# Last weight slots of both FFNs and of mixer one's output taken tile by tile, with the norms of early tiles beside them

**Profiler page.** The page is one execution under the profiler, slowest core; times in us unless marked ns, Lnnn a source line. Parts: engine busy times, 40 slices in busy tenths (PEclk is TensorE's granted clock), DMA queues, the critical chain, the costliest instruction groups (busy, mean ns, idle before and its releaser), DMA issues. The chain is left out here.

```text
span 3056.5 us, 37419 instructions
## 1 busy us (share of the span) xinstructions
PE 2836.2 (93%) x14079; PEld 2400.9 (79%) x14079; DVE 2007.1 (66%) x3467; ACT 1066.7 (35%) x1564; POOL 923.4 (30%) x614
## 2 busy tenths in 40 slices
PE   7999979987899799997986799999999999999998
PEld 6888868855577688886854689998889999898776
DVE  6754345377622774335454369989589898998887
ACT  3222232242522422223235234555533333333333
POOL 0000000041410000000004235766777777775320
PEclk9999989978899899998997899999999999999999
DMA  8763313101132674431200124656888988888995
GB/s 283 262 225 104 110 42 104 57 1 37 42 89 70 218 249 144 84 117 67 66 20 31 70 81 152 203 181 185 303 330 326 333 315 327 311 327 313 343 352 190
DMA packets 305617, 539.96 MB, mean 177 GB/s; under 512 B 19016, under 2 KB 199596, under 8 KB 287660
## 3 DMA queue, kind: packets, MB, share of 16 engines
q1 hardware_dynamic: 211792, 375.07, 35.6%
q0 software_dynamic: 36864, 134.23, 12.1%
q10 hardware_dynamic: 56796, 28.45, 3.6%
HBM read 498.88 MB, written 38.82 MB: 176 GB/s over the span
## 5 line engine op out<-in xcount | busy, mean ns | idle before, releaser
L173 PE MATMUL ps<-query_h_hi,expert_u_hi 128*128 128x384 f32 (+1 forms) x1152 | 399.9, 347 | 1.9 <-PEq L626 0.9
L173 PE MATMUL ps<-query_h_lo,expert_u_hi 128*128 128x384 f32 (+1 forms) x1152 | 395.8, 344 | 0.0
L2124 POOL TENSOR_TENSOR expert_u_lo<-feat,expert_u_hi 128x1024 fp32r<-128x1024 f32 x142 | 349.7, 2464 | 127.2 <-ACT expert_u_hi L2385 125.8
L173 PE MATMUL ps<-expert_v_hi,expert_w_hi 128*128 128x512 f32 x768 | 303.1, 395 | 10.1 <-DVE expert_w_lo L2292 7.5
L173 PE MATMUL ps<-expert_v_hi,expert_w_lo 128*128 128x512 f32 x768 | 301.3, 392 | 0.0
L173 PE MATMUL ps<-expert_v_lo,expert_w_hi 128*128 128x512 f32 x768 | 301.0, 392 | 0.0
L2297 DVE TENSOR_TENSOR expert_v_lo<-peer_s,expert_v_hi 128x1024 fp32r<-128x1024 f32 x128 | 206.7, 1615 | 123.4 <-ACT expert_v_hi L2393 122.9
L173 PE MATMUL ps<-ffn_h_hi,ffn_w_hi 128*128 128x512 f32 x704 | 279.4, 397 | 7.6 <-PEq L338 2.8
L173 PE MATMUL ps<-ffn_h_lo,ffn_w_hi 128*128 128x512 f32 x704 | 276.0, 392 | 0.0
L173 PE MATMUL ps<-ffn_h_hi,ffn_w_lo 128*128 128x512 f32 x704 | 276.0, 392 | 0.0
L222 DVE TENSOR_TENSOR ffn_w_lo<-ffn_w_raw,ffn_w_hi 128x2048 fp32r<-128x2048 f32 x65 | 148.8, 2290 | 150.4 <-ACT ffn_w_hi L218 150.4
(11 more groups left out here) (472 smaller groups left out, 6426.3 us busy)
## 6 DMA issues: line engine op xcount, KB each, us to landing
feat<-in_expert_u_blocks SPq DMA_DIRECT2D x64, 1024.0 KB
peer_s<-in_expert_v_blocks SPq DMA_DIRECT2D x64, 1024.0 KB
gate_rows<-expert_gates SPq DMA_DIRECT2D x31, 768.0 KB
ffn_w_raw<-in_w_gate SPq DMA_DIRECT2D x44, 512.0 KB, 6.9
ffn_w_raw<-in_w_up SPq DMA_DIRECT2D x44, 512.0 KB, 7.9
ffn_w_raw<-in_w_down SPq DMA_DIRECT2D x22, 1024.0 KB, 4.9
gate_rows<-in_w_mod SPq DMA_DIRECT2D x21, 1024.0 KB, 7.0
gate_rows<-in_w_ada SPq DMA_DIRECT2D x18, 1024.0 KB, 5.7
```

The costliest lines, as they stand in the source:

```text
L173: return nc.tensor.matmul(out, lhsT, rhs, start=start, stop=stop, skip_group_check=True)
L2124: nc.gpsimd.tensor_tensor(u_lo[:, n % 2, :, :], u_raw[:, n // 2 % 2, n % 2, :, :], u_hi[:, n % 2, :, :], ALU.subtract).then_inc(u_lo_done, 1)
```

**Timings so far.**

- median of 3 runs: 3057.12 us (3055.87 to 3059.47)
- the profiled execution's own time: 3058.29 us
- its span in the profile: 3056.5 us
- mean granted TensorE clock: 0.959
- PE busy: 2836.2 us (93%)
- DVE busy: 2007.1 us (66%)
- ACT busy: 1066.7 us (35%)
- POOL busy: 923.4 us (30%)

**Reference program.**

```python
h = rms_norm(x, g_pre_ffn1) * (1 + sc1) + sh1
x = x + 0.5 * gt1 * rms_norm(swiglu(h, w_gate1, w_up1, w_down1), g_post_ffn1)
u = rms_norm(x, g_pre_mix) * (1 + sc2) + sh2
y = hybrid_mixer(u, ...)                      # ends with z @ w_o
x = x + gt2 * rms_norm(y, g_post_mix)
h = rms_norm(x, g_pre_ffn2) * (1 + sc3) + sh3
x = x + 0.5 * gt3 * rms_norm(swiglu(h, w_gate2, w_up2, w_down2), g_post_ffn2)
# then the second block: rms_norm(x, g_norm1) * (1 + sc) + sh, its mixer, its experts
```

**Change tried.** In each FFN's second half the last two down slots go together: banks 0 to 3 (tiles 0 and 1) take first one slot and then the other, and banks 4 to 7 take both slots bank by bank. The output product of mixer one does the same with its last two slots. The post-norm, gate and sum of tiles 0 to 2 and the next norm and scaling of tiles 0 and 1 move into those stages (`PostNorm`); a new stage, `stage_norm_close`, does what remains for tiles 2 and 3, then the transposes and the first products as before. The first weight slot of the next part is loaded at the end of the part before into half of `feat`, and the second at the start of `stage_norm_close`; the FFN's second slot is split at the start of the FFN's main stage.

The modulation sums over partitions become rows: a column of ones in a 32-wide stationary operand places each chunk's sum in a PSUM row, chunk after chunk, and the rows are transposed at the end of each half. The PE loop over FFN chunks is unrolled. In attentions whose score rows are at most 512 wide, the turned probabilities get two PSUM regions, and the copies by VectorE and ScalarE signal separately.

```diff
+    put("one_row", np.tile(np.arange(P // MOD_COLS + 14)[None] == P // MOD_COLS - 1, (P, 1)))
...
+    def load_early(self, sp, srcs):
+        for at, k, src in srcs:
+            w = src.shape[-1]
+            sp.dma_start(self.feat_slots[:, 1, at:at + k * w].rearrange("p (k n) -> p k n", k=k), src).then_inc(self.early_in, 16)
+            self.early_count += 16
...
+    def take_early(self, b, dmas):
+        self.early, self.early_in, self.early_count = b.feat_slots[:, 1, :], b.early_in, b.early_count
+        self.unseen = [dmas, 0]
+    def round_early(self, act):
+        act.wait_ge(self.early_in, self.early_count)
+        self.nc.scalar.activation(self.hi[:, 0, :], self.early, ACT.Copy).then_inc(self.hi_done, 1)
+    def rest_early(self, dve):
+        dve.wait_ge(self.hi_done, 1)
+        self.nc.vector.tensor_tensor(self.lo[:, 0, :], self.early, self.hi[:, 0, :], ALU.subtract).then_inc(self.lo_done, 1)
...
-                ws.round(act, 1, 1, 32, SLOT, first=True)
...
-                ws.rest(dve, 1, 1, SLOT)
...
+        self.sum_rows = [b.tok[:, 0, 0:P], b.feat[:, 7, 0:P]]
...
-    def sums(self, pe, c, j):
+    def sums(self, pe, c, j, first=False):
         pe.wait_ge(self.part, (c + 1) * DC)
-        sum_columns(self.nc, self.b, self.acc[:, j, :], self.b.ps[:, 6, :], c * MOD_COLS).then_inc(self.summed, 1)
-    def keep(self, dve, first, last):
+        row = self.b.const("one_row")[:, c:c + ROWS]
+        for q in range(MOD_COLS):
+            ins = mm(self.nc, self.b.ps[q * ROWS:(q + 1) * ROWS, 6, 0:P], row, self.acc[:, j, q * P:(q + 1) * P], first, True)
+        ins.then_inc(self.summed, 1)
+    def keep_sums(self, dve, last, batch):
         dve.wait_ge(self.summed, last)
-        cols = self.b.mod[:, self.mod_at + first * MOD_COLS:self.mod_at + last * MOD_COLS]
-        self.nc.vector.tensor_tensor(cols, cols, self.b.ps[:, 6, first * MOD_COLS:last * MOD_COLS], ALU.add).then_inc(self.out, 1)
+        self.nc.vector.tensor_copy(self.sum_rows[batch], self.b.ps[:, 6, 0:P]).then_inc(self.sums_kept, 1)
+    def turn_sums(self, pe, batch):
+        pe.wait_ge(self.sums_kept, batch + 1)
+        self.nc.tensor.transpose(self.b.ps[:, 6, P:2 * P], self.sum_rows[batch],
+                                 self.b.const("identity")).then_inc(self.sums_turned, 1)
+    def keep(self, dve, first, last, batch):
+        dve.wait_ge(self.sums_turned, batch + 1)
+        for c in range(first, last):
+            cols = self.b.mod[:, self.mod_at + c * MOD_COLS:self.mod_at + (c + 1) * MOD_COLS]
+            at = P + ROWS - 1 - c
+            ins = self.nc.vector.tensor_tensor(cols, cols, self.b.ps[:, 6, at:at + P:ROWS], ALU.add)
+        ins.then_inc(self.out, 1)
...
+class PostNorm:
+    def __init__(self, nc, b, tag, row, gated_from, scaled_from):
+        self.nc, self.b, self.row = nc, b, row
+        self.gated_from, self.scaled_from = gated_from, scaled_from
...
+    def junk(self):
+        return self.b.feat[:, 0:2, :].rearrange("p a n -> p (a n)")
+    def tok_root(self, act, i):
+        b = self.b
+        self.nc.scalar.activation(self.junk(), b.tok[:, i, :], ACT.Square,
+                                  accum_out=b.post_stat[:, i:i + 1]).then_inc(self.tok_squares, 1)
+        root_mean(self.nc, b, act, b.post_stat[:, i:i + 1], D, self.tok_squares, i + 1, self.tok_rooted)
+    def add_tok(self, dve, i):
+        nc, b, n = self.nc, self.b, i - self.gated_from + 1
+        if self.gated_from == 0:
+            dve.wait_ge(self.tok_rooted, i + 1)
+        nc.vector.reciprocal(b.post_stat[:, i:i + 1], b.post_stat[:, i:i + 1]).then_inc(self.tok_rstd, 1)
+        dve.wait_ge(self.tok_rstd, n)
+        nc.vector.scalar_tensor_tensor(b.tok[:, i, :], b.tok[:, i, :], b.post_stat[:, i:i + 1], b.rows[:, self.row, :],
+                                       ALU.mult, ALU.mult).then_inc(self.gated, 1)
+        dve.wait_ge(self.gated, n)
+        nc.vector.tensor_tensor(b.x[:, i, :], b.x[:, i, :], b.tok[:, i, :], ALU.add).then_inc(self.added, 1)
+    def x_root(self, act, i):
+        b = self.b
+        if i >= self.gated_from:
+            act.wait_ge(self.added, i - self.gated_from + 1)
+        self.nc.scalar.activation(self.junk(), b.x[:, i, :], ACT.Square,
+                                  accum_out=b.stat[:, i:i + 1]).then_inc(self.squares, 1)
+        root_mean(self.nc, b, act, b.stat[:, i:i + 1], D, self.squares, i - self.scaled_from + 1, self.rooted)
+    def scale(self, dve, i):
+        nc, b, n = self.nc, self.b, i - self.scaled_from + 1
+        dve.wait_ge(self.rooted, n)
+        nc.vector.reciprocal(b.stat[:, i:i + 1], b.stat[:, i:i + 1]).then_inc(self.rstd, 1)
+        dve.wait_ge(self.rstd, n)
+        nc.vector.tensor_scalar(b.tok[:, i, :], b.x[:, i, :], b.stat[:, i:i + 1], None, ALU.mult).then_inc(self.scaled, 1)
+def stage_norm_close(nc, b, tag, scale_at, shift_at, h_hi, h_lo, post_row, ws, load_second, chunks, tiles=None):
+    norm = PostNorm(nc, b, tag, post_row, TT - 1, TT - 2)
...
+    def factors(k):
+        return b.scale_cols[:, scale_at, k:k + 1], b.mod[:, shift_at * DC + k:shift_at * DC + k + 1]
+    with nc.Block() as block:
+        @block.sync
+        def _(sp):
+            load_second(sp)
+        @block.scalar
+        def _(act):
+            norm.x_root(act, TT - 2)
+            ws.round_early(act)
+            norm.x_root(act, TT - 1)
+            if tiles:
+                ws.round(act, 1, 1, *ws.first, first=True)
+            act.wait_ge(ws.lo_done, 1)
+            for k in range(0, DC, 2):
+                scale, shift = factors(k + 1)
+                act.wait_ge(turned, k + 2)
+                nc.scalar.activation(b.feat[:, k + 1, :], b.ps[:, k + 1, :], ACT.Identity, bias=shift,
+                                     scale=scale).then_inc(moved_act, 1)
+                act.wait_ge(moved_dve, k // 2 + 1)
+                nc.scalar.activation(h_hi[:, k, :], b.feat[:, k, :], ACT.Copy).then_inc(hi_done, 1)
+                act.wait_ge(moved_act, k // 2 + 1)
+                nc.scalar.activation(h_hi[:, k + 1, :], b.feat[:, k + 1, :], ACT.Copy).then_inc(hi_done, 1)
+        @block.vector
+        def _(dve):
+            def low(k):
+                dve.wait_ge(hi_done, k + 1)
+                nc.vector.tensor_tensor(h_lo[:, k, :], b.feat[:, k, :], h_hi[:, k, :], ALU.subtract).then_inc(lo_done, 1)
+            norm.add_tok(dve, TT - 1)
+            norm.scale(dve, TT - 2)
+            ws.rest_early(dve)
+            norm.scale(dve, TT - 1)
+            for k in range(0, DC, 2):
+                scale, shift = factors(k)
+                dve.wait_ge(turned, k + 1)
+                nc.vector.tensor_scalar(b.feat[:, k, :], b.ps[:, k, :], scale, shift, ALU.mult,
+                                        ALU.add).then_inc(moved_dve, 1)
+                if k >= 2:
+                    low(k - 2)
+                    low(k - 1)
+            low(DC - 2)
+            low(DC - 1)
+            if tiles:
+                ws.rest(dve, 1, 1, ws.first[1])
+        @block.tensor
+        def _(pe):
+            ident = b.const("identity")
+            for i in range(TT):
+                if i >= TT - 2:
+                    pe.wait_ge(norm.scaled, i - (TT - 2) + 1)
+                for k in range(DC):
+                    ins = nc.tensor.transpose(b.ps[:, k, i * P:(i + 1) * P], b.tok[:, i, k * P:(k + 1) * P], ident)
+                    if i == TT - 1:
+                        ins.then_inc(turned, 1)
+            pe.wait_ge(ws.lo_done, 1)
+            for k in range(chunks):
+                pe.wait_ge(hi_done, k + 1)
+                pe.wait_ge(lo_done, k + 1)
+                for bank in range(TT if tiles else 1):
+                    if k == 0:
+                        pe.wait_ge(moved_act if bank % 2 else moved_dve, bank // 2 + 1)
+                    if tiles:
+                        w = tiles[0].shape[-1]
+                        ins = split_products(nc, b.ps[:, bank, 0:w], tiles[1](k, bank), ws.parts(0, k * w, w), k == 0, False)
+                    else:
+                        ins = split_products(nc, b.ps[:, bank, :], ws.parts(0, k * P, P), (h_hi[:, k, :], h_lo[:, k, :]),
+                                             k == 0, k == DC - 1)
+            if tiles:
+                ins.then_inc(ws.used, 1)
...
                 sp.wait_ge(late.rows_in, 16 * len(late.gates))
+                b.load_early(sp, early)
...
+                for step in (("tok", 0), ("tok", 1), ("x", 0), ("x", 1), ("tok", 2), ("tok", 3)):
+                    i = step[1]
+                    if step[0] == "tok":
+                        act.wait_ge(y_out, 8 + 2 * (i + 1))
+                        norm.tok_root(act, i)
+                    else:
+                        norm.x_root(act, i)
...
+                        if last:
+                            late.keep_sums(dve, n - 2, 0)
...
+                    def y_of(n_bank):
                         i, half = n_bank // 2, n_bank % 2
```

(180 more changed lines are left out.)

109 lines of the change are left out of this document (52 added, 57 removed).

**Predicted.** The prediction took the hand-overs to be bound by a serial VectorE and ScalarE chain while TensorE idles. Savings of 30 - 3 + 7 + 6 + 2 = 42 us gave 3015 us, between 2996 and 3035.

**After the run.** Faster: a run takes 1.6% less time than it did.

The changed kernel takes 3008.78 us (median of 4 runs, 3005.39 to 3012.74) against 3057.47 us before: a ratio of 0.9844, 95% interval 0.983 to 0.9858, or 48.7 us less. The profiled execution took 3005.39 us.

The account below looks back on a forecast made before the run.

Parts of the forecast that it names:

- A serial chain on VectorE and ScalarE: At three hand-overs between parts, TensorE idles for this chain: 25 us becomes 14 to 15, saving about 10 each, 30 in all.
- The second slot's load behind the boundary: At the hand-overs, loading the second weight slot only after the stage boundary may give back 3 us in all.
- A second PSUM region for turned probabilities: In two attentions, copy waits of 11.1 and 7.1 us shrink; other waits keep part, so 7 us are counted.
- Row sums: In both FFNs, modulation sums as rows with a small stationary side save 3 us per FFN, 6 in all.
- Splits behind the boundary: Weight-slot splits moved behind a stage boundary save 2 us.
- The strongest way to end slower: Last two slots stall TensorE on splits, late loads hold ScalarE 10 us each time: 3066 us; slower given 0.04.

**Why the prediction was right, and which of its steps missed.**

The kernel went from 3057.5 to 3008.8 us; the forecast was 3015 us, between 2996 and 3035. **The main cause of the gain is the three hand-overs between parts, 34 of the 48.7 us.** A hand-over is the time from the start of a part's last product to the start of the next part's first one: from the first FFN to mixer one, from there to the second FFN, and from that to mixer two. With the other parts undone (modulation sums as columns, one PSUM region for turned probabilities) and the gate rows fetched two chunks later, the kernel still gained 38.6 us, and its hand-overs lasted 14.5, 14.8 and 14.3 us, where they had lasted 25.9, 26.2 and 25.8.

- *A serial chain on VectorE and ScalarE sets the end of a hand-over; 14 to 15 us of it remain, so 10 us go each time.* Right in mechanism, a little low: 14.7, 14.8 and 14.3 us remain and 11.2, 11.4 and 11.4 are saved, 34 in all where 30 were counted. The forecast counted only operations that still stand behind the last product, at their measured durations (2.7 for a gate and sum, 2.3 for a split), and that held.
- *Why tiles 0 to 2 finish in time.* Their products must end early. With the last two slots multiplied one after the other over all tiles, and the norms still beside them, each hand-over was 3.6 to 4.2 us longer and the kernel 12.3 us slower. With the first slot of the next part loaded only behind the boundary, ScalarE waited 3.6 us for it in the first hand-over, each was 3.5 to 4.3 us longer, and the kernel 13.4 us slower. With either left out some 7 of the 11 us remain, so neither alone carries the gain.
- *The second slot's load behind the boundary gives back 3 us.* Mis-sized: ScalarE waited 0.47 us for it in the first hand-over, not at all in the second and 0.64 us in the third, and the hand-overs came out within the estimate that leaves this load out.
- *A second PSUM region for turned probabilities is worth 7 of the 18.2 us waited there.* Right in mechanism, too low: the two attentions became 4.5 and 5.6 us shorter, 10.1 in all; with one region and the same separate signals they had their old lengths, 60.5 and 55.5 us. Some of the wait returned as waits for GpSimd's scaling (3.7 and 2.5 us, from 1.5 and 1.2).
- *Row sums save 6 us in all.* Too low: a chunk of the FFN takes 11.47 us where it takes 11.83 with sums as columns, 9.4 us over 26 sums; with columns the kernel took 3019.2 us, 10.5 more. Four sums, recorded as eight products, took 0.95 us as one-column products behind a 128x128 stationary load and 0.43 us as products of 128 columns behind a 32-wide one. The Trainium skill, "TensorEngine Tiling (Array Packing)", section "Instruction Overhead", says that a product with one moving column has the latency of one with 60. The trace does not contradict that: a product with one column is recorded at 242 ns, hardly less than the 285 ns of one with 128; none with 60 was measured.
- *Splits behind the boundary save 2 us.* Somewhat low: with the other parts undone the first FFN's last product still came 3.6 us earlier. TensorE's wait at the FFN's first boundary fell from 2.81 to 0.30 us, and seven products behind it no longer start 0.43 us apart but 0.23.
- *The step that was missing: the second FFN got slower, 378.5 us for 375.0, although its sums were shorter.* The change stores the gate rows one chunk later but fetches them back at the same chunk, so one chunk (10.9 us) lies between, not two (21.8 us before). ScalarE waits for the store to land before it issues the fetch, until 20.5 us after the store was issued, and rounds no weight slot meanwhile; TensorE then idled 6.65 us and its next products started 0.43 us apart instead of 0.23 for some 3 us. With the fetch two chunks later the wait is gone, the second FFN takes 370.1 us and the kernel 3000.9 us: the hold cost 8 us. The first FFN stores two rows and not four: the second had landed 11.4 us after the first was issued, just when the fetch was reached, and ScalarE was idle for 0.9 us there, the issuing included.
- *The strongest way to end slower, that the last two slots, needed earlier, stall TensorE on their splits.* It did not come about: besides the wait of 6.65 us, all waits for the FFNs' low parts make 1.2 us.

That the total came out 6 us from the forecast is partly luck: two terms that were too low (10.1 for 7, 9.4 for 6) and hand-overs 4 us better than thought, with nothing to see of the 3 us given back for late loads, were partly offset by a loss of 8 us that was not in the sum. Without that loss the kernel takes 3000.9 us, 14 under the forecast.

**What to carry to other kernels.**

Where one part ends in a row-wise norm and the next begins with it, finish the tiles one after the other in the last weight slots, so that the norms of early tiles run beside the products of late ones; then load the next weights early enough for the shorter chain. Count what still stands behind the last product, operation by operation, and what may run beside it drops out. When an issue is moved on an engine that computes too, look up what it waits for next: a store and the fetch that depends on it need their landing time between them (20.5 us here, where 10.9 were left), or the engine's computing stops with it.

**What was not expected of the hardware.**

- Four stores of a gate row each, from columns to rows (1024 values of 4 bytes), issued within 2.3 us on ScalarE's queue, took until 20.5 us after the first issue. In the second FFN each of the four took 10.7 to 18.8 us to land, in the first FFN, where two are issued together, 9.5 and 11.0 us, whereas the FFNs' 1 MB down slots took 5.0 us (median). While the four were under way the DMA engines, weight loads included, were busy for 82% of the time and moved 57 GB/s; in the 26 us before, 30% of the time at 81 GB/s (a window in us and its length, busy us of PE, PEld, DVE, ACT and POOL with their counts, then granted TensorE clock, DMA share and GB/s):

```profile
1214.00:1240.00 26.00, 26.00 (x116) 21.46 (x115) 10.72 (x17) 7.28 (x7) 0.00 (x0) 1.00 0.30 81
1240.00:1266.00 26.00, 26.00 (x115) 21.21 (x113) 5.07 (x5) 4.32 (x5) 0.00 (x0) 1.00 0.82 57
```

  The Trainium skill, "DMA: Bandwidth & Descriptors", section "Specifications", gives 512 bytes as the least transfer for the full rate, and pieces of 4 bytes at these times agree with it.
- The eight records of four row sums start in two groups of four, 6 to 7 ns apart within a group and 113 ns from one group to the next; those of four column sums mostly start 112 ns apart. The Trainium skill, "TensorEngine Tiling (Array Packing)", section "When to Use Tiling", counts a stationary side of 32 columns as fit for four column tiles side by side; four starts that close are what one would see then, but the ends are modelled in the profile, and no run here measured the overlap by itself.
